# A token's inverse root: reciprocal of two columns, spread over the partitions by TensorE, in a network of two blocks

### Which function is being tuned?

```python
EPS = 1e-6

def rmsnorm_2(x, g):
    xf = x.astype(jnp.float32)
    y = xf * lax.rsqrt(jnp.mean(xf * xf, -1, keepdims=True) + EPS)
    return (y * g.astype(jnp.float32)).astype(x.dtype)

def macaron_half_ffn(x, pre_g, post_g, w_gate, w_up, w_down):
    h = rmsnorm_2(x, pre_g)
    h = (jax.nn.silu(h @ w_gate) * (h @ w_up)) @ w_down
    return x + 0.5 * rmsnorm_2(h, post_g)
```

### Which lines change?

The sum over features of a token's squares becomes one number a token: the squares are now the stationary operand and one column of ones the moving one, and the sums stand as two columns of 128 tokens (128 x 2). ScalarE takes the root of two columns, VectorE the reciprocal of two columns. VectorE then multiplies the identity by each column, which gives two diagonal 128 x 128 tiles, TensorE multiplies a matrix of ones by each diagonal, which gives the 128 x 256 form in PSUM, and VectorE copies it into `late_scale`. This is done in three functions, at seven places in all. The `keep_warm` products behind the sums go from 6 to 1 and 3 at the start, and from 5 to 1 and 2 elsewhere: one product before the spreading, the rest behind it. In the half network two of the four tiles that VectorE scales behind the last product go to ScalarE, which now scales tiles 6, 7 and 4 before the root and 5, 2 and 3 after it.

```diff
 # load_and_norm (the same is done in project_late and ffn)
-                act.activation(root[:, :], k.ps[:, 7, 0:T], ACT.Sqrt, bias=k.eps(), scale=1.0 / D)\
+                act.activation(roots[:, 0, :], k.ps[:, 7, 0:TB], ACT.Sqrt, bias=k.eps(), scale=1.0 / D)\
                    .then_inc(S["root_ready"], 1)
...
-                pe.matmul(k.ps[:, 7, 0:T], k.const("ones"), squares[:, 0, :], start=True, stop=True)\
-                  .then_inc(S["sum_ready"], 1)
-                keep_warm(k, pe, 6, 0)
+                token_sums(k, pe, 7, squares[:, 0, :], True, True).then_inc(S["sum_ready"], 1)
+                keep_warm(k, pe, 1, 0)
+                spread_tokens(k, pe, S, 6, diagonals)
+                keep_warm(k, pe, 3, 0)
...
                 v.wait_ge(S["root_ready"], 1)
-                v.reciprocal(k.late_scale[:, :], root[:, :])
+                inverse_diagonals(k, v, own, S, roots, diagonals)
+                v.wait_ge(S["scale_spread"], 1)
+                v.tensor_copy(k.late_scale[:, :], k.ps[:, 6, 0:T])
...
+def token_sums(k, pe, bank, tile, start, stop):
+    for tb in range(TB):
+        last = pe.matmul(k.ps[:, bank, tb:tb + 1], tile[:, P * tb:P * tb + P], k.const("ones")[:, 0:1],
+                         start=start and tb == 0, stop=stop, skip_group_check=True)
+    return last
+
+def inverse_diagonals(k, v, own, S, roots, diagonals):
+    own.did(v.reciprocal(roots[:, 1, :], roots[:, 0, :]))
+    own.settle()
+    for tb in range(TB):
+        v.tensor_scalar(diagonals[:, tb, :], k.const("identity"), roots[:, 1, tb:tb + 1], None, ALU.mult)\
+         .then_inc(S["diagonals_ready"], 1)
+
+def spread_tokens(k, pe, S, bank, diagonals):
+    for tb in range(TB):
+        pe.wait_ge(S["diagonals_ready"], tb + 1)
+        last = pe.matmul(k.ps[:, bank, P * tb:P * tb + P], k.const("ones"), diagonals[:, tb, :], start=True, stop=True)
+    last.then_inc(S["scale_spread"], 1)
...
 # ffn, behind the last product
-                keep_warm(k, pe, 5, 1)
+                keep_warm(k, pe, 1, 1)
+                spread_tokens(k, pe, S, 0, diagonals)
+                keep_warm(k, pe, 2, 1)
...
-                for t in (6, 7):
+                for t in (6, 7, 4):
                     act.activation(k.xn[:, t, :], acc[:, t, :], ACT.Copy, scale=k.column(post, t))
...
-                for t in (4, 5):
+                for t in (5, 2, 3):
...
-                for t in range(4):
+                for t in range(2):
                     v.tensor_scalar(k.xn[:, t, :], acc[:, t, :], k.column(post, t), None, ALU.mult)
```

More of the change, by code:

```diff
@@ L335, in load_and_norm @@
     with ExitStack() as ctx:
-        squares, root = k.sbuf(ctx, "squares", KT, T), k.sbuf(ctx, "root", T)
-        table_load = k.sbuf(ctx, "table_load", 1)
+        squares, table_load = k.sbuf(ctx, "squares", KT, T), k.sbuf(ctx, "table_load", 1)
+        roots, diagonals = k.sbuf(ctx, "token_roots", 2, TB), k.sbuf(ctx, "root_diagonals", TB, P)
         with k.nc.Block() as block:
@@ L1116, in _ @@
                 act.wait_ge(S["sum_ready"], 1)
-                act.activation(root[:, :], k.ps[:, sum_bank, 0:T], ACT.Sqrt, bias=k.eps(), scale=1.0 / D)\
+                act.activation(roots[:, 0, :], k.ps[:, sum_bank, 0:TB], ACT.Sqrt, bias=k.eps(), scale=1.0 / D)\
                    .then_inc(S["root_ready"], 1)
@@ L1135, in _ @@
                 pe.wait_ge(S["most_added"], 1)
-                pe.matmul(k.ps[:, sum_bank, 0:T], k.const("ones"), squares[:, 0, :], start=True, stop=False)
+                token_sums(k, pe, sum_bank, squares[:, 0, :], True, False)
                 pe.wait_ge(S["squares_ready"], KT)
-                pe.matmul(k.ps[:, sum_bank, 0:T], k.const("ones"), squares[:, KT - 1, :], start=False, stop=True)\
-                  .then_inc(S["sum_ready"], 1)
-                keep_warm(k, pe, 5, banks[0])
+                token_sums(k, pe, sum_bank, squares[:, KT - 1, :], False, True).then_inc(S["sum_ready"], 1)
+                keep_warm(k, pe, 1, banks[0])
+                spread_tokens(k, pe, S, sum_bank, diagonals)
+                keep_warm(k, pe, 2, banks[0])
             @block.vector
@@ L1160, in _ @@
                 v.wait_ge(S["root_ready"], 1)
-                v.reciprocal(k.late_scale[:, :], root[:, :])
+                inverse_diagonals(k, v, own, S, roots, diagonals)
+                v.wait_ge(S["scale_spread"], 1)
+                v.tensor_copy(k.late_scale[:, :], k.ps[:, sum_bank, 0:T])
 def project_in(k, m, mem, mem_parts):
@@ L2591, in ffn @@
         squares, scale = sb("squares", KT, T), sb("inverse_rms", 2, T)
-        table_load = sb("table_load", 1)
+        roots, diagonals, table_load = sb("token_roots", 2, TB), sb("root_diagonals", TB, P), sb("table_load", 1)
         if final:
@@ L2605, in _ @@
             def _(pe):
[L2606 to L2610, removed]
                 def down(f):
@@ L2634, in _ @@
                 pe.wait_ge(S["squares_ready"], 8)
-                ones_sum(0, squares[:, 6:8, :], True, False)
+                token_sums(k, pe, 0, squares[:, 6, :], True, False)
+                token_sums(k, pe, 0, squares[:, 7, :], False, False)
                 pe.wait_ge(S["most_added"], 1)
-                ones_sum(0, squares[:, 0:1, :], False, True).then_inc(S["sum_ready"], 1)
-                keep_warm(k, pe, 5, 1)
+                token_sums(k, pe, 0, squares[:, 0, :], False, True).then_inc(S["sum_ready"], 1)
+                keep_warm(k, pe, 1, 1)
+                spread_tokens(k, pe, S, 0, diagonals)
+                keep_warm(k, pe, 2, 1)
             @block.scalar
@@ L2671, in _ @@
                     act.wait_ge(S["x_scaled"], 4)
-                for t in (6, 7):
+                for t in (6, 7, 4):
                     act.activation(k.xn[:, t, :], acc[:, t, :], ACT.Copy, scale=k.column(post, t))
                 act.wait_ge(S["sum_ready"], 2)
-                act.activation(scale[:, 0, :], k.ps[:, 0, 0:T], ACT.Sqrt, bias=k.eps(4), scale=4.0 / D)\
+                act.activation(roots[:, 0, :], k.ps[:, 0, 0:TB], ACT.Sqrt, bias=k.eps(4), scale=4.0 / D)\
                    .then_inc(S["root_ready"], 1)
-                for t in (4, 5):
+                for t in (5, 2, 3):
                     act.activation(k.xn[:, t, :], acc[:, t, :], ACT.Copy, scale=k.column(post, t))
@@ L2733, in _ @@
                     v.wait_ge(S["x_scaled"], 4)
-                for t in range(4):
+                for t in range(2):
                     v.tensor_scalar(k.xn[:, t, :], acc[:, t, :], k.column(post, t), None, ALU.mult)
                 v.wait_ge(S["root_ready"], 2)
-                v.reciprocal(k.late_scale[:, :], scale[:, 0, :])
+                inverse_diagonals(k, v, own, S, roots, diagonals)
+                v.wait_ge(S["scale_spread"], 1)
+                v.tensor_copy(k.late_scale[:, :], k.ps[:, 0, 0:T])
             @block.gpsimd
```

### What did one profiled run look like?

How to read it: one execution, slowest core, us unless ns; L and a number is a source line. 1 busy time by engine, 2 the same in 40 slices (tenths; PEclk the granted TensorE clock), 3 DMA queues, 4 the chain that set the end, 5 groups by cost and what they waited for, 6 DMA issues and landing times. The chain is left out here.

```text
span 2497.6 us, 40907 instructions
## 1 busy us (share of the span) xinstructions
PE 2203.9 (88%) x16106; PEld 1811.3 (73%) x16106; DVE 1622.4 (65%) x3161; ACT 998.8 (40%) x1906; POOL 525.7 (21%) x541
## 2 busy tenths in 40 slices
PE   8988999877756766877999999999999898998998
PEld 7988989623322322322899997999999776888998
DVE  6676756665655665654666866766766868647666
ACT  5553545432332332332444435443534564014343
POOL 0000002667666666766100000000000000000000
PEclk9999999889889889989999999999999999999999
DMA  5530555799989999999455541455455432002563
GB/s 204 178 107 5 177 161 186 274 364 392 356 338 392 357 348 383 362 359 380 153 183 181 178 138 58 150 184 185 147 183 179 148 104 85 3 3 86 191 185 113
DMA packets 140318, 509.45 MB, mean 204 GB/s; under 512 B 15968, under 2 KB 16608, under 8 KB 139744
## 3 DMA queue, kind: packets, MB, share of 16 engines
q1 hardware_dynamic: 65824, 237.32, 29.7%
q0 software_dynamic: 73728, 268.47, 28.1%
q10 hardware_dynamic: 576, 1.05, 0.2%
HBM read 505.72 MB, written 1.05 MB: 203 GB/s over the span
## 5 line engine op out<-in xcount | busy, mean ns | idle before, releaser
L2329 PE MATMUL ps<-v_rows,subkeys 128*128 128x512 f32 x1024 | 508.6, 652 | 202.7 <-issue 135.6
L228 ACT ACTIVATE weights_high<-weights 128x1024 fp32r<-128x1024 f32 x428 | 451.9, 1059 | 524.6 <-PE ps L263 399.0
L261 PE MATMUL ps<-moving_high,weights_high 128*128 128x256 f32 x2224 | 639.7, 288 | 8.6 <-DVE moving_low L1071 3.2
L235 DVE TENSOR_TENSOR weights_low<-weights,weights_high 128x1024 fp32r<-128x1024 f32 x423 | 517.9, 1227 | 181.5 <-ACT weights_high L228 176.4
L262 PE MATMUL ps<-moving_low,weights_high 128*128 128x256 f32 x2224 | 630.5, 283 | 0.0
L263 PE MATMUL ps<-moving_high,weights_low 128*128 128x256 f32 x2224 | 630.4, 283 | 0.0
L2329 PEld LDWEIGHTS ps<-v_rows,subkeys 128*128 128x128 f32 x1024 | 208.1, 209 | 501.8 <-issue 501.3
L2522 DVE CUSTOM_DVE_ANT_0 u_rows<-u_rows,ps 128x1024 f32<-128x1024 f32 x256 | 306.8, 1218 | 213.5 <-DMA u_rows<-in_peer_u,experts 169.0
L261 PEld LDWEIGHTS ps<-moving_high,weights_high 128*128 128x128 f32 x2224 | 427.9, 192 | 14.2 <-issue 11.1
L262 PEld LDWEIGHTS ps<-moving_low,weights_high 128*128 128x128 f32 x2224 | 428.0, 192 | 0.6
L263 PEld LDWEIGHTS ps<-moving_high,weights_low 128*128 128x128 f32 x2224 | 427.6, 192 | 0.0
(11 more groups left out here) (571 smaller groups left out, 3180.5 us busy)
## 6 DMA issues: line engine op xcount, KB each, us to landing
weights<-in_l_ffn SPq DMA_DIRECT2D x264, 512.0 KB, 4.1
weights<-in_w_in SPq DMA_DIRECT2D x44, 512.0 KB, 4.1
weights<-in_l_in SPq DMA_DIRECT2D x24, 512.0 KB, 3.8
weights<-in_l_rkv SPq DMA_DIRECT2D x24, 512.0 KB, 3.6
weights<-in_w_ckv SPq DMA_DIRECT2D x16, 512.0 KB, 4.3
weights<-in_w_up_pair SPq DMA_DIRECT2D x8, 512.0 KB, 3.5
weights<-in_w_mix_out SPq DMA_DIRECT2D x8, 512.0 KB, 4.1
weights<-in_w_cq SPq DMA_DIRECT2D x8, 512.0 KB, 4.3
```

What stands on the lines that cost most here:

```text
L228: act.activation(self.high[:, c % SPLIT, :], self.source(c), ACT.Copy).then_inc(self.rounded, 1)
L235: v.tensor_tensor(self.low[:, c % SPLIT, :], self.source(c), self.high[:, c % SPLIT, :].bitcast(F32), ALU.subtract).then_inc(self.split, 1)
L261: pe.matmul(out, lhs.high, rhs.high, start=start, stop=False)
L2329: last = pe.matmul(k.ps[:, 2 * tb + half, :], diagonal[:, i % DIAGONALS, :], v_rows[:, i % V_RING, 512 * half:512 * half + 512], start=i < ...
```

### How long did it take before?

| what | value |
|---|---|
| time, median of 3 runs | 2501.64 us (2500.83 to 2502.99) |
| profiled execution: its time | 2499.6 us |
| profiled execution: span | 2497.6 us |
| TensorE matmuls busy | 2203.9 us, 88% of the span |
| VectorE busy | 1622.4 us, 65% |
| ScalarE busy | 998.8 us, 40% |
| mean granted TensorE clock | 0.954 |
| reciprocals of 128 x 256 into `late_scale` | 7 of 1.752 us: 1 at the start, 2 late projections, 4 half networks |

### What happened to the run time?

About level: a run takes 0.20% more time than it did.

The kernel became slower: 2507.5 us as a median of 42 runs (2499.3 to 2519.7), against 2502.0 us of the kernel before in as many runs (2495.8 to 2513.1). The ratio is 1.0020, with a 95% interval from 1.0011 to 1.0029. The profiled execution took 2508.3 us, with a span of 2506.5 us.

The account below looks back on a forecast made before the run. The prediction took a ScalarE and VectorE chain, not TensorE, to bound the kernel where the change acts. Saving 0.33 us a place, 2.3 us at seven, of which 1.6 us was expected, gave 2500.0 us, between 2497.3 and 2502.3.

Parts of the forecast that it names:

- the saving: At each stage's end: the shorter chain saves 0.33 us a place, 2.3 us at seven; 1.6 us expected to remain.
- The new chain, from the root's start to the complete scale, takes 1.93 us instead of 2.26 us.: At stage ends: small root and reciprocal, diagonals, spreading, copy and 0.10 us of hand-overs take 1.93 us, against 2.26 us before.
- TensorE's warming products end about 2.2 us after the root's start and leave a third to all of the saving.: At stage ends: two warming products behind the spreading add 0.93 us on TensorE; between a third and all the saving remains.
- It happens at seven places.: Across the kernel: the chain stands at seven places, so 0.33 us saved at each gives 2.3 us.
- Fewer warming products let the clock fall, 1 us at each of six places, 2507.6 us, at 4 in 100.: Next stage's start: the granted clock falls, 1 us at each of six places, 2507.6 us; slower by over 0.2%: 0.04.

### Why was the prediction wrong?

An end is here the stretch from the last squares of a half network or late projection to the first scaling of the next stage, six in all; a fall is one of TensorE's granted clock from 2.4 to 1.2 GHz; the spreading is the pair of products with the diagonals; warming products are those of `keep_warm`.

The main cause: at the ends of the half networks the changed kernel leaves TensorE with pauses and products of one column where it had wide sums and five warming products, and there the granted clock fell to 1.2 GHz. In its profile that happened at two of four half networks, whose ends then took 5.17 and 5.29 us instead of 4.22 and 4.21, and behind the second of them 0.70 us more were lost. On top of that, warming products behind the spreading ended every stage, later than the old reciprocal had, and ate the saving.

What shows it: with the change kept but TensorE's pauses filled and one product less behind the spreading, the clock held at all ends and the ratio to the kernel before was 0.9994 (0.9978 to 1.0010), against 1.0020 (1.0011 to 1.0029) of the change. That kernel keeps the new start, the narrow sums and the new division of tiles between ScalarE and VectorE, so none of these alone makes the loss. Over the profiles, a fall came at none of 16 half network ends in the four kernels with the old half network (though with one warming product instead of five it came right behind three of them), at 8 of 12 in the three with the new one and its pauses, and at none of 4 with the pauses filled. With the half network alone put back no end had a fall; that kernel's ratio, 1.0005 (0.9988 to 1.0022), is too wide to tell it from the change by time alone.

Point by point:

- *The new chain, from the root's start to the complete scale, takes 1.93 us instead of 2.26 us.* Nearly right. It took 2.01 us, so 0.25 us were saved and not 0.33; 0.06 to 0.09 us more came from the sums ahead of it, which the forecast left out. Where nothing else held the stage up, an end got 0.31 to 0.34 us shorter, as the kernel with the pauses filled shows at five of six ends.
- *TensorE's warming products end about 2.2 us after the root's start and leave a third to all of the saving.* This step failed. They ended 2.42 us after the root's start (1568.34 less 1565.92): the first of the two behind the spreading started at 1.39 us, and the two took 1.03 us, not 0.93. The next stage started 0.30 us after them. With the clock at full speed an end thus took 0.06 to 0.09 us longer than before (0.46 us at the very end), and nothing of the saving was left. The forecast's own numbers didn't carry the third either: 2.2 us against 2.26 leave 0.06 us of 0.33. In the kernel before, two warming products more made each end 0.72 us longer, with nothing else changed.
- *It happens at seven places.* At the start no gain stands clear of the spread between profiles (6.99 to 7.41 us from the last squares to the first scaling with the new start, 6.76 to 7.28 us with the old one), so six places were left.
- *Fewer warming products let the clock fall, 1 us at each of six places, 2507.6 us, at 4 in 100.* The sum had no term for a fall, and this was the side that the time came out on; its chance was set far too low. That the total came so near is luck: in the profile falls came at two half networks and at no late projection, and the price of one varied. With no product behind the spreading, the second half network's end lost 0.20 us itself and 2.35 us in the next stage, whose first 17.4 us had a mean clock of 0.86 of the full one. The kernel before with one warming product instead of five, its arithmetic untouched, lost 1.64 us behind that same half network; its whole time is less sure, a ratio of 1.0016 (1.0000 to 1.0032) and medians of 2503.9 and 2502.7 us.

The order of the two losses: taking one of the two products behind the spreading away removed the wait at the late projections (the next stage 0.30 us after the copy, an end of 3.01 us instead of 3.41) but left the kernel at a ratio of 1.0023 (1.0007 to 1.0039), with falls at two half networks. The time came down when the pauses were filled as well. The split of the loss in microseconds is less sure than the order: the six ends took 26.25 us in the changed kernel and 23.55 us before, with the 0.70 us behind one of them 3.4 us, while the medians differ by 5.5 us. The falls move from run to run, and one profile shows one draw of them.

What stays open: whether the narrow sums, the pauses or the smaller number of warming products do most to let the clock fall was not separated. A pause of 0.69 us ahead of the sums alone doesn't: the kernel before had it too, ahead of wide sums, and its clock held. With narrow sums kept, pauses filled and one warming product more, it held at four half networks of one profile. At the very end of the kernel the first scaling came 0.67 us after the last of TensorE's and VectorE's work in every kernel with the new half network, and 0.30 us after it in those with the old one; no run explains this 0.37 us.

### What carries over to other kernels?

Where stages end when all engines have ended, a filler on TensorE has two jobs and one limit: it must cover TensorE's pauses and keep its work dense, and it must end before the engine that makes the stage's last result. When a chain is shortened, count the filler again, ahead of the pauses and not behind the last product. A fall of the clock can be paid at the stage's end, in the stage behind, or in both (0.95 us and nothing behind at the changed kernel's first half network, 0.20 and 2.35 us at the second half network with no product behind the spreading), so read the granted clock from the last full work to well into the next stage.

### What did the runs show of the hardware that was not expected?

- The clock fell beside pauses well under a microsecond, where the work between them was sparse: with pauses of 0.69 and 0.33 us around 1.5 us of products of one column, it fell at two of four half networks; with pauses of 0.25 us and none, and one warming product more, at none. The Trainium skill ("TensorE: Matmul & The Clock Gate", section "What's actually happening") says that the watch over TensorE's activity runs free and isn't reset by a kernel's start. The trace fits a watch that keeps its own time: the same function kept the clock at the second and fourth half network of the changed kernel and lost it at the first and third. What a kernel's start does to it, no run here shows.
- A float32 product of 128 x 128 with one column is far from free: twelve records, six products, took 1.50 us, nearly as long as three products with 256 columns before (six records in 1.56 us).
- A reciprocal of 128 x 256 takes 1.75 us and one of 128 x 2 takes 0.17 us. But two diagonals, two products and a copy cost most of the difference: 1.54 us lie between the end of the small reciprocal and the end of the copy (1567.93 less 1566.39).
